# Key and value copies for half of the samples only, and started later, in a decoder layer on eight cores

## What was changed

The internal bf16 tensors hold eight samples instead of sixteen, and only samples 8 to 15 are copied. The six copies issued ahead of the pooling part and the eight within its loop are gone. The first copy is issued in the loop over `g2` at 6, after the load of w_pool, six more follow at 10, 14, ..., 30, and nine after the loop: 16 in all. In attention samples 0 to 7 are loaded from the f32 inputs by DMAs that turn them into bf16 on the way to SBUF; the wait for the copies stands ahead of sample 8.

```diff
--- before.py
+++ after.py
@@ -158,8 +158,9 @@
     kTs = din("kTs", [16, 128, KC, NMEM])
     vs = din("vs", [16, 128, 2, D])
 
-    kTb = nc.dram_tensor("kTb", [16, 128, KC, NMEM], BF16, kind="Internal").ap()
-    vb = nc.dram_tensor("vb", [16, 128, 2, D], BF16, kind="Internal").ap()
+    KVF = 8
+    kTb = nc.dram_tensor("kTb", [16 - KVF, 128, KC, NMEM], BF16, kind="Internal").ap()
+    vb = nc.dram_tensor("vb", [16 - KVF, 128, 2, D], BF16, kind="Internal").ap()
     w_gate = din("w_gate", [22, 128, KC, 256])
     w_up = din("w_up", [22, 128, KC, 256])
     w_down = din("w_down", [NGRP, 8, 128, 8, 256])
@@ -1640,7 +1641,7 @@
 
             for k in range(kv_done[0], kv_done[0] + n):
                 out, src = ((kTb, kTs), (vb, vs))[k % 2]
-                pool.dma_start(out=out[k // 2], in_=src[k // 2], max_dma_last_dim=8192).then_inc(*sig.dma("kv_cast", k))
+                pool.dma_start(out=out[k // 2], in_=src[KVF + k // 2], max_dma_last_dim=8192).then_inc(*sig.dma("kv_cast", k))
             kv_done[0] += n
 
         kv_done = [0]
@@ -1675,7 +1676,6 @@
         pool.dma_start(out=XSH, in_=xsh, max_dma_last_dim=8192).then_inc(*sig.dma("xsh", 0))
         load(("ip", 0), w_in_p[0])
         load(("ip", 1), w_in_p[1])
-        kv_cast(6)
         pool.wait_ge(*sig.at("table_step", "last_y"))
         pool.memset(UT[:, :, 0, 128:K1], 0.0).then_inc(*sig.up("ut_zero", 0))
         pool.memset(UT[0:64, :, 1, 128:K1], 0.0).then_inc(*sig.up("ut_zero", 1))
@@ -1698,7 +1698,6 @@
         for m in range(8):
             if 2 < m + 2 < 8:
                 load(("ip", m + 2), w_in_p[m + 2])
-            kv_cast(1)
             if m in POOL_M:
                 pool.wait_ge(*sig.at("e_zero", 2))
                 pool.wait_ge(*drained(t_p[m][1]))
@@ -1717,13 +1716,14 @@
                 pool.wait_ge(*full(t_b[(g2 - 4) // 2, 1]))
             tt(D4[g2 % 4], COEF[:, g2, :].unsqueeze(2).to_broadcast([128, 8, 64]),
                I64R.unsqueeze(1).to_broadcast([128, 8, 64]), ALU.mult).then_inc(*sig.up("d4", g2))
-            if g2 % 4 == 2:
-                kv_cast(1)
             if g2 == 6:
                 pool.wait_ge(*sig.at("pt_done", 7))
                 pool.wait_ge(*sig.at("es_rolled", 7))
                 pool.dma_start(out=WPL, in_=w_pool.rearrange("b p k n -> p b k n")).then_inc(*sig.dma("wpl", 0))
-        kv_cast(10)
+            if g2 >= 6 and g2 % 4 == 2:
+                kv_cast(1)
+        kv_cast(9)
+        assert kv_done[0] == 2 * (16 - KVF)
 
         pool.wait_ge(*full(t_wp[7][2]))
         pool.wait_ge(*sig.at("h0_step", "start"))
@@ -1772,10 +1772,11 @@
             load(*order[k])
         for b in range(8):
             load(("q", b), w_q[b])
-        pool.wait_ge(*sig.total("kv_cast"))
         for q in range(16):
-            load(("sk", q), kTb[q])
-            load(("sv", q), vb[q])
+            if q == KVF:
+                pool.wait_ge(*sig.total("kv_cast"))
+            load(("sk", q), kTs[q] if q < KVF else kTb[q - KVF])
+            load(("sv", q), vs[q] if q < KVF else vb[q - KVF])
         for b in range(8):
             load(("wo", b), w_o[b])
         for p in range(3):
```

## The computation

```python
def layer(x, mk, mv, ...):
    u = x @ w_in
    a_out, new_pool = pool_mixer(u[..., :D_POOL], pool_buf, pos0, w_pool, pool_scale)
    b_out, new_re, new_im = ssm_mixer(u[..., D_POOL:], h0_re, h0_im, ...)   # 64 groups, gated by w_glu
    mix = jnp.concatenate([a_out, b_out], axis=-1) @ w_out
    h = layer_norm(ALPHA * x + mix, ln1_g, ln1_b)
    h = layer_norm(ALPHA * h + cross_attn(h, mk, mv, w_q, w_o), ln2_g, ln2_b)
    f, new_conv = conv_ffn(h, conv_buf, w_gate, w_up, conv_w, conv_b, w_down)
    return layer_norm(ALPHA * h + f, ln3_g, ln3_b), ...

def cross_attn(h, k, v, w_q, w_o):                 # 4 heads of 512, 256 memory tokens
    q = (h @ w_q).reshape(nb, t, N_XHEADS, XHEAD_DIM)
    s = jnp.einsum('bthd,bmhd->bhtm', q, k).astype(jnp.float32) * (XHEAD_DIM ** -0.5)
    p = jax.nn.softmax(s, axis=-1).astype(v.dtype)
    o = jnp.einsum('bhtm,bmhd->bthd', p, v).reshape(nb, t, N_XHEADS * XHEAD_DIM)
    return o @ w_o
```

## The kernel as it stood

| | |
|---|---|
| time before, median of 3 runs | 2194.87 us (2188.8 to 2210.02) |
| the profiled execution | 2200.62 us, its slowest core's span 2198.8 us |
| TensorE busy | 1848.6 us (84%), granted clock 0.919 |
| VectorE busy | 1042.8 us (47%) |
| ScalarE busy | 608.0 us (28%) |
| GpSimd busy | 344.6 us (16%) |
| software DMA queue | 199.20 MB, 55.8% of the engines' span |
| one copy in HBM, issue to landing (median) | 46.9 us (keys), 46.5 us (values) |
| one load of a bf16 copy, issue to landing (median) | 13.7 us (keys), 11.5 us (values) |

### Its profile

The page is one execution under the profiler, slowest core; times in us unless marked ns, Lnnn a source line. Parts: engine busy times, 40 slices in busy tenths (PEclk is TensorE's granted clock), DMA queues, the critical chain, the costliest instruction groups (busy, mean ns, idle before and its releaser), DMA issues.

```text
span 2198.8 us, 35776 instructions; the slowest of 8 cores (2167.5 to 2198.8 us)
## 1 busy us (share of the span) xinstructions
PE 1848.6 (84%) x12738; PEld 1137.4 (52%) x12748; DVE 1042.8 (47%) x2168; ACT 608.0 (28%) x1283; POOL 344.6 (16%) x428
## 2 busy tenths in 40 slices
PE   6991735166999799878979997999999999999994
PEld 2450323034666566655646664666666666666562
DVE  6941358871223900643885435344344333333487
ACT  2120125042112511541453330230131132033244
POOL 2021335000233100112320000000000000000332
PEclk9995877587999999879989998999999999999997
DMA  9639999999777952997035444343442443534613
GB/s 166 106 46 119 122 130 112 114 111 247 129 129 130 168 96 70 313 290 123 6 53 77 67 59 67 58 79 50 86 75 51 72 74 68 87 64 87 114 63 102
DMA packets 64380, 229.67 MB, mean 104 GB/s; under 512 B 6672, under 2 KB 17808, under 8 KB 59472
## 3 DMA queue, kind: packets, MB, share of 16 engines
q0 software_dynamic: 49312, 199.20, 55.8%
q1 hardware_dynamic: 14896, 28.19, 4.3%
HBM read 377.36 MB, written 49.05 MB: 194 GB/s over the span
## 4 chain that ended last, share of the span: by engine, by line
PE 66%; DVE 12%; DMA 10%; issue 6%; another core or an unknown queue 3%; ACT 2%; DVEq 0%; POOL 0%; ACTq 0%; POOLq 0%; SPq 0%
PE psb L838 29%; PE psb L700 14%; PE psb L854 8%; PE psb L525 5%; DVE RT L1165 4%; PE psb L873 3%; DVE TS L1165 2%; DMA wbt<-w_o 2%; DMA ws<-w_glu 2%; DMA WIP<-w_in_p 1%; PE psb L719 1%; PE psb L554 1%; DVE LNT L1165 1%; DMA XPRE<-xp 1%
## 5 line engine op out<-in xcount | busy, mean ns | idle before, releaser
L838 PE MATMUL psb<-AT,ws 128*128 128x364 bf16 (+1 forms) x4128 | 645.4, 318 | 2.0 <-DVE UE L1567 2.0
L838 PEld LDWEIGHTS psb<-AT,ws 128*128 128x128 bf16 x4128 | 402.7, 98 | 244.3 <-issue 3.8
L854 PE MATMUL psb<-ACTG,ws 128*128 128x364 bf16 (+1 forms) x1344 | 218.4, 323 | 19.3 <-DVE RT L1165 10.7
L1165 DVE TENSOR_TENSOR RT<-RT,psb 128x364 f32<-128x364 f32 (+1 forms) x288 | 140.9, 527 | 192.0 <-PE psb L854 121.0
L854 PEld LDWEIGHTS psb<-ACTG,ws 128*128 128x128 bf16 x1344 | 132.6, 99 | 104.5 <-issue 27.6
L700 PE MATMUL psb<-AT,ws 128*128 128x364 bf16 (+1 forms) x1056 | 170.5, 324 | 9.6 <-DMA ws<-w_o 8.7
L1567 DVE CAST UE<-psb 128x364 bf16<-128x364 f32 x88 | 43.1, 531 | 249.6 <-PE psb L838 249.6
L1547 DVE SCALAR_TENSOR_TENSOR CA<-GE,CW,CA 128x128 f32<-128x128 f32 (+3 forms) x264 | 135.9, 570 | 52.9 <-ACT CA L1143 48.0
L1635 POOL TENSOR_TENSOR LNT<-LNT,RT 128x364 f32<-128x364 f32 (+2 forms) x98 | 123.2, 1257 | 187.9 <-DVE RT L1165 147.3
L700 PEld LDWEIGHTS psb<-AT,ws 128*128 128x128 bf16 x1056 | 104.6, 99 | 75.0 <-issue 15.1
L1165 DVE TENSOR_TENSOR RT<-RT,LNT 128x364 f32<-128x364 f32 (+2 forms) x224 | 142.7, 705 | 0.7
(11 more groups left out here) (255 smaller groups left out, 2442.1 us busy)
## 6 DMA issues: line engine op xcount, KB each, us to landing
ws<-w_gate POOLq DMA_DIRECT2D x22, 1024.0 KB, 9.5
ws<-w_up POOLq DMA_DIRECT2D x22, 1024.0 KB, 9.5
kTb<-kTs POOLq DMA_DIRECT2D x16, 1024.0 KB, 46.9
vb<-vs POOLq DMA_DIRECT2D x16, 1024.0 KB, 46.5
ws<-w_down POOLq DMA_DIRECT2D x32, 512.0 KB, 6.5
ws<-kTb POOLq DMA_DIRECT2D x10, 1024.0 KB, 13.7
ws<-vb POOLq DMA_DIRECT2D x10, 1024.0 KB, 11.5
RT<-xr SPq DMA_DIRECT2D x4, 2180.0 KB, 31.3
```

Source lines behind the costliest of these rows:

```text
L838: ins = pe.matmul(out=bank(t)[:, 0:c1 - c0], lhsT=W[:, kc, (f % 2) * 128:(f % 2) * 128 + 128], rhs=AT[:, kc, c0:c1], start=(kc == 0), stop ...
L854: ins = pe.matmul(out=bank(t)[:, 0:c1 - c0], lhsT=W[:, fl, (mo % 2) * 128:(mo % 2) * 128 + 128], rhs=ACTG[gi % 2][:, fl, c0:c1], start=(fl ...
L1165: tt = lambda out, a, b, op: dve.tensor_tensor(out=out, in0=a, in1=b, op=op)
```

## Forecast, written ahead of the run

The prediction took full DMA engines as the bound, early behind the copies and later in attention. From 2195 us it took 84 us (60 + 12 + 12) and added 35 us for attention: 2146 us, range 2112 to 2178 us.

## Timing with the edit

Faster: a run takes 1.6% less time than it did.

The changed kernel takes 2160.06 us (median of five), against 2190.82 us for the kernel before (also of five): a ratio of 0.9843, with a 95% interval of 0.9806 to 0.9881. The forecast was 2146 us with a range of 2112 to 2178 us. One execution of the changed kernel, and some of those of the experiments, had one die at a lower clock; the ratios and the experiments' times leave them out. The profiled execution took 2162.84 us.

What follows compares the result with a forecast made beforehand.

Steps and rivals of the forecast that it cites:

- The pooling part: Pooling part: TensorE waits 68.1 us for w_in_p tiles behind the copies; about 60 us come back, VectorE's sums limiting next.
- The state load: The state load, behind the last w_in_p tile, holds the chain for 20.32 us; 12 us come back.
- w_glu: Gated unit: TensorE waits 15.9 us for w_glu behind the copies; 12 us come back, the least sure term.
- Attention: Attention, DMA engines full: f32 samples take 12.05 us against 6.6; six and a half grow 5.4 us each, 35 us.
- The way to the other side: Pooling gives back only some 25 us, f32 samples at 115 GB/s cost 94: 2264 us; chance of over 1% slower 0.04.

## Afterwards

### Why the time fell by 31 us and not by 49

**The cause.** The w_in_p tiles of the pooling part are loaded by the same software DMA queue as the copies and behind them. Before, TensorE waited 68.1 us for these tiles; with the copies started only at the end of the pooling part that wait is gone and the part ends at 244.2 us instead of 305.4 us (means of eight cores). This is the main cause of the gain: with the changed kernel's sixteen copies put back where they stood, the wait was 68.5 us again and the kernel took 2224.62 us instead of 2160.06. What takes more than half of the gain back is attention: f32 sources come in at 169 GB/s where bf16 sources come in at 319 to 341, and the stage grew from 157.3 to 199.0 us; with bf16 sources for all samples it took 157.6 us and the kernel 2129.17 us.

**The pooling part.** The prediction took back 60 of the 68 us, with the sums on VectorE as the next limit. It was 61.2 us, and of TensorE's waits for w_in_p none is left; the next tiles wait once, 5.6 us, for the sums on VectorE. This step was right.

**The state load.** The prediction took 12 us, from a load that held the chain for 20.32 us. The load did get quick (4.3 us): SyncE now issues it at 243.7 us, before the first copy (245.1 us), and no longer into engines full of copies, where it took 19.4 us again once the copies were put back. But between the end of pooling and the w_glu loads only 6.9 us were gained (167.7 to 160.8 us). Of the 20.32 us VectorE had waited for 14.9, and 13.4 in the mean of the cores; that wait is gone. Part of the gain was lost again at once: VectorE's work on the state that follows took 22.5 us instead of 16.6 (means of eight cores). One of its multiplications alone took 6.30 us on six of the eight cores, against 1.69 at most before. In that time GpSimd computed products of its own; before, it was waiting for TensorE when VectorE began on the state. That the two engines held each other up wasn't tested. This term was too large by 5 us.

**w_glu.** The prediction took 12 us, from a wait of 15.9 us, and called it the least sure. The copies drained in time: the loads landed 14.0 us after issue instead of 52.8, and TensorE's wait for them is gone. From the w_glu loads to the query projection 6.6 us were gained (340.2 to 333.6 us). What was off is where the price was read: 15.9 us is the wait on the slowest core alone. On the eight cores of the trace before it was 6.9, 0, 7.9, 0, 3.0, 18.1, 15.9 and 16.1 us, 8.5 us in the mean. The three cores that had waited 15.9 to 18.1 us gained 13.4 to 17.8 us in this stretch, the two that hadn't waited lost about 3, and the core that is slowest after the change is one of these two. No remnant of the queue is left: with only eight copies instead of sixteen the w_glu loads were issued at the same time (404.8 us) and landed after 13.7 us. This term was too large by 5 us.

**Attention, the step that missed most.** The prediction had the mechanism, engines that are full and a source of twice the size, and 35 us; it was 41.7. It put both the price of a sample and the number of samples that pay it a little too low. The rates were not those of the stage with full engines. The 174 GB/s for f32 sources came from the w_o loads. Of the two windows for bf16 sources, the one with 316 GB/s was full only to 0.95, and the one with 317 ends with 10 us at 227 GB/s, in which w_o loads already run; between 910 and 970 us the same trace shows 336 to 343 GB/s. In the changed kernel's stage the rates are 169 and 319 to 323 GB/s. With 169 and 330 a sample's 2.1 MB take 12.4 and 6.4 us, so the price is about 6.0 us and not 5.4, an estimate. Going from eight to twelve f32 samples measured the same price, 5.98 us each. And 41.7 / 6.0 is 7.0 samples, where the prediction counted 6.5: by that price, what was loaded ahead spared one sample and not one and a half.

**The sum.** 61.2 + 6.9 + 6.6 = 74.7 us early against a forecast of 84, and 41.7 us late against 35: 33.0 us are left, the mean span fell by 32.7, the timed median by 30.8. The pooling term came out 1 us better than forecast and the other three 5 to 7 us worse each, all on the same side. The median of the kernel before is also 4 us below the 2195 us that the forecast started from, so the measured time is 14 us above the forecast of 2146 us, and still in its range. The way to the other side that the prediction priced didn't come: the pooling part gave back 61.2 us and not some 25, and f32 samples came at 169 GB/s and not at the copies' 115.

**Why both halves of the change are needed.** Halving the copies without starting them later: 2224.62 us, since the wait for w_in_p stays and attention pays. Starting later without halving: 2279.39 us, since 33.5 MB of copies don't fit between the end of pooling and w_glu, and TensorE waits 159.3 us for w_glu behind them. Each alone is slower than the kernel before, by 1.4% and 3.9%; together they are 31 us faster.

**What could set the rate of the engines.** Three kinds of transfer fill the DMA engines in these traces, at rates that look far apart: 114 GB/s for copies in HBM from f32 to bf16, 169 GB/s for f32 sources into bf16 tiles, 319 to 341 GB/s for bf16 sources. Counted by what crosses the HBM's interface they are alike: 114 written and twice that read is 342 GB/s; 169 delivered is 338 GB/s read; the last is 319 to 341 GB/s read. The Trainium skill, page "HBM Reference", section "Specifications (TRN2)", gives about 358 GB/s as a core's share when both cores of a pair stream; the traces lie 5 to 11% below, and come near it for the copies only with the writes counted. That this share is the limit fits all three rates and wasn't tested by itself; for short stretches more came through, 419 and 433 GB/s in two neighbouring slices of 2.25 us at the start of attention before the change. By the measured rates a direct f32 load of a sample is 12.4 us of the engines, and a copy with the later load 18.2 (2.1 MB at 115 GB/s) and 6.4 us of them: the copy costs more in total and by this reckoning pays only where its share falls into a stretch in which the engines have nothing urgent, as the scan here.

**Which queue.** With all 32 copies waiting, w_glu, issued by GpSimd into the copies' own queue, landed 193.8 us after issue (median of two), while the residual input, issued by SyncE 18 us later and more than four times as large in sum, landed after 36.6 us (median of four). The Trainium skill, page "DMA: Bandwidth & Descriptors", section "Queues, rings and completion order", says that each DMA engine goes round its queues packet by packet. By that rule a load in another queue shares the engines with the copies but doesn't wait for them to drain, and the traces agree with both. The residual input landed long before w_glu, yet in the changed kernel, where the copies were done, it took 22.7 us; and the state load, also SyncE's, took 20.3 us beside the copies and 4.3 us ahead of them.

### What to carry to other kernels

Bulk transfers without a near deadline belong behind the urgent loads of their own queue, and their volume has to drain before the next urgent load is asked for: both conditions held here only together. Price a transfer with a change of type by the bytes that it reads and writes in HBM, which made the three rates here alike, and not by those that it delivers, and take the rates from a window in which the stage itself keeps the engines full. Read a wait on all cores before pricing it, and when it is to vanish, look for what ends just before it in the same stretch.

### What the runs showed that was not expected

With the sixteen copies in the old places the DMA engines were idle during VectorE's scan (share 0.02), and before they were full (1.01); VectorE was busy for 94.89 us of 114 and 95.52 us of 113, and from the w_pool load to the w_glu loads it was 165.0 and 167.7 us. As far as these two kernels show, full DMA traffic cost that stretch 3 us at most. And the copies' own rate hardly depends on what the compute engines do: 112 GB/s before and 114 after during the scan, 109 and 116 with all compute engines of the core idle.
